# State-space scan over four time steps at a time instead of two, with the extra matrices made on GpSimd

## The edit

A "quad" (four pairs) takes the place of the duo, and four time steps are folded into one, so that the scan has 64 steps and there are 8 rounds instead of 16. There are four lags of input matrices and four of output matrices. Lags 0 and 1 are made as before; GpSimd makes lags 2 and 3 from them by one complex factor, in 16 small units for the output matrices (during mla and early mlp0) and 8 larger ones for the input matrices (in mlp0, between the fetches of modulation pieces). Each unit loads its part from DRAM and stores the product there. The DRAM store grows from 4 to 9 matrices of 1 MB. The first half of the matrices is loaded before the scan; the second half is loaded during the scan by SyncE's queue, into the places of the first. The products of input and output matrices within a fold, made once during mla before, are now made in each round. The diff, cut to its core:

```diff
-DUOS = PAIRS // 2
+QUADS = PAIRS // 4
+STEP = 4
+K4 = L // STEP
...
+        s5_store = nc.dram_tensor("s5_store", (9, P, 2048), F32, kind="Internal").ap()
...
+        s5B = mod[:, 0:4096].rearrange("p (s j r n) -> p s j r n", s=4, j=STEP, r=2)
+        s5C = operands[:, 4096:8192].rearrange("p (s j r n) -> p s j r n", s=4, j=STEP, r=2)
+        s5b0 = wide_row[:, :].rearrange("p (s r n) -> p s r n", s=4, r=2)
+        s5G = mod[:, 6976:7168].rearrange("p (s d c) -> p s d c", s=2, d=3)
...
+        def s5_fetch(eng, part, m0, m1, loaded):
+            cols, slots = slice(L * m0, L * m1), slice(m0 % 4, m0 % 4 + m1 - m0)
+            dst, n = (s5B, 4) if part == "B" else (s5C, 0)
+            for j in range(STEP):
+                eng.dma_start(dst[:, slots, j].rearrange("p s r n -> p s (r n)"),
+                              s5_store[n + j, :, cols].rearrange("p (s n) -> p s n", n=L)).then_inc(loaded, 16)
+            if part == "C":
+                eng.dma_start(s5b0[:, slots].rearrange("p s r n -> p s (r n)"),
+                              s5_store[8, :, cols].rearrange("p (s n) -> p s n", n=L)).then_inc(loaded, 16)
...
+                    for m in range(4, QUADS):
+                        sp.wait_ge(bu_ps, m - 3)
+                        if m > 4:
+                            sp.wait_ge(s5_loaded[1], 64 * (m - 4))
+                        s5_fetch(sp, "B", m, m + 1, s5_loaded[1])
+                        sp.wait_ge(x_used, m - 3)
+                        if m > 4:
+                            sp.wait_ge(s5_loaded[2], 80 * (m - 4))
+                        s5_fetch(sp, "C", m, m + 1, s5_loaded[2])
...
+                def inputs(j):
+                    if j == 0:
+                        pe.wait_ge(s5_loaded[0], 16 * 9)
+                    elif j >= 4:
+                        pe.wait_ge(s5_loaded[1], 64 * (j - 3))
+                    for r in range(2):
+                        for step in range(STEP):
+                            for q in range(4):
+                                a = 32 * q
+                                last = pe.matmul(ps[:, 4 + q, K4 * r:K4 * (r + 1)], s5B[a:a + 32, j % 4, 3 - step, r, :],
+                                                 uT[a:a + 32, j, K4 * step:K4 * (step + 1)], start=(step == 0), stop=(step == 3))
+                    last.then_inc(bu_ps, 1)
+                inputs(0)
+                for i in range(QUADS + 1):
+                    if i < QUADS:
                         pe.wait_ge(bu_rot, i + 1)
                         s = i % 2
-                        pe.matmul(ps[:, 4 + s, :], ident[:, :], rot_a[:, s, :], start=True, stop=False)
-                        pe.matmul(ps[:, 4 + s, :], ident[:, :], rot_b[:, s, :], start=False, stop=True).then_inc(w_ps, 1)
+                        pe.matmul(ps[:, s, :], ident[:, :], rot_a[:, s, :], start=True, stop=False)
+                        pe.matmul(ps[:, s, :], ident[:, :], rot_b[:, s, :], start=False, stop=True).then_inc(w_ps, 1)
+                        if i + 1 < QUADS:
+                            inputs(i + 1)
+                        if i == 0:
+                            pe.wait_ge(modb_out, 16)
+                        if i >= 2:
+                            pe.wait_ge(y_ok, i - 1)
+                        if i >= 4:
+                            pe.wait_ge(s5_loaded[2], 80 * (i - 3))
+                        for r in range(2):
+                            for q in range(4):
+                                a = 32 * q
+                                last = pe.matmul(ps[a:a + 32, 2 + i % 2, L:L + 96], s5b0[:, i % 4, r, a:a + 32],
+                                                 s5C[:, i % 4, 0:3, r, a:a + 32], start=(r == 0), stop=(r == 1))
+                        last.then_inc(s5p_ps, 1)
                     if i >= 1:
                         e = i - 1
-                        m = e // 2
-                        if e % 2 == 0:
-                            if m == 0:
-                                pe.wait_ge(modb_out, 16)
-                            if m >= 2:
-                                pe.wait_ge(y_ok, m - 1)
-                            pe.matmul(ps[:, 2 + m % 2, 0:P], s5G[:, m, :], uT[:, m, 0:P], start=True, stop=False)
+                        pe.wait_ge(s5t_ok, 13 + e + 1)
+                        for d in range(3):
+                            for q in range(4):
+                                a = 32 * q
+                                pe.matmul(ps[a:a + 32, 2 + e % 2, K4 * d:3 * K4], s5G[a:a + 32, e % 2, d, :], uT[a:a + 32, e, 0:K4 * (3 - d)],
+                                          start=(d == 0), stop=False)
                         pe.wait_ge(x_rot, e + 1)
-                        xs = (xa[:, e % 2, :], xb[:, e % 2, :])
-                        for q, (r, x) in enumerate((r, x) for r in range(2) for x in xs):
-                            for pp in range(2):
-                                a, n = 64 * (e % 2) + 32 * pp, pp * L + r * P
-                                pe.matmul(ps[a:a + 32, 2 + m % 2, 1:P], s5C[:, 0, m, r, a:a + 32], x[:, n:n + P - 1], start=False, stop=(q == 3))
-                        for q, (r, x) in enumerate((r, x) for r in range(2) for x in xs):
-                            for pp in range(2):
-                                a, n = 64 * (e % 2) + 32 * pp, pp * L + r * P
-                                last = pe.matmul(ps[a:a + 32, 2 + m % 2, P:L], s5C[:, 1, m, r, a:a + 32], x[:, n:n + P],
-                                                 start=(q == 0), stop=(q == 3))
+                        terms = [(r, x[:, e % 2, :]) for r in range(2) for x in (xa, xb)]
+                        for step in range(3):
+                            for n, (r, x) in enumerate(terms):
+                                for q in range(4):
+                                    a, k = 32 * q, P * q + K4 * r
+                                    pe.matmul(ps[a:a + 32, 2 + e % 2, K4 * step + 1:K4 * (step + 1)], s5C[:, e % 4, step + 1, r, a:a + 32],
+                                              x[:, k:k + K4 - 1], start=False, stop=(step == 2 and n == 3))
+                        for n, (r, x) in enumerate(terms):
+                            for q in range(4):
+                                a, k = 32 * q, P * q + K4 * r
+                                last = pe.matmul(ps[a:a + 32, 2 + e % 2, 3 * K4:L], s5C[:, e % 4, 0, r, a:a + 32],
+                                                 x[:, k:k + K4], start=(n == 0), stop=(n == 3))
                         last.then_inc(x_used, 1)
...
+            def a2_rows():
+                act.wait_ge(s5p_ps, 14)
+                act.activation(a2_row, ps[0:64, 6, 0:P], ACT.Copy).then_inc(s5t_ok, 1)
+                act.wait_ge(s5t_ok, 13)
+                act.dma_start(s5_rows, a2_row).then_inc(s5_kept[1], 16)
+            def a2_tables():
+                act.wait_ge(s5_kept[1], 32)
+                act.wait_ge(s5_kept[0], S5_C)
+                for ri in range(2):
                     for i in range(4):
-                        a = 32 * i
-                        last = act.activation(s5G[a:a + 32, 4 * b:4 * b + 4, a:a + 32],
-                                              ps[a:a + 32, 6 + b, :].rearrange("p (m n) -> p m n", m=4)[:, :, a:a + 32], ACT.Copy)
-                    last.then_inc(s5g_ok, 1)
+                        src = s5_rows[PAIRS * ri:PAIRS * (ri + 1), :].rearrange("(m i) n -> i m n", i=4)[i:i + 1]
+                        act.dma_start(a2_tab[ri][32 * i:32 * i + 32], src.to_broadcast([32, KT, P])).then_inc(s5_kept[2], 16)
...
+                def same_chunk(m):
+                    act.wait_ge(s5p_ps, 15 + m)
+                    if m >= 2:
+                        act.wait_ge(x_used, m - 1)
+                    act.activation(s5G[:, m % 2].rearrange("p d c -> p (d c)"), ps[:, 2 + m % 2, L:L + 96], ACT.Copy).then_inc(s5t_ok, 1)
...
+                for i in range(2, QUADS):
+                    if i < QUADS - 1:
                         whole_turns(i + 1)
                     table(i)
                     if i == 2:
                         hi(c + 6)
+                    same_chunk(i - 2)
...
+                            dve.wait_ge(s5p_pool, 29)
+                            for kept, n in zip(s5_kept, S5_LAST):
+                                dve.wait_ge(kept, n)
                             scale_vectors(2, AR[:, 1024:2048])
...
-                for i in range(DUOS + 1):
-                    if i == 2:
+                for i in range(QUADS + 1):
+                    if i == 1:
                         lo(c + 6)
-                    if i < DUOS:
+                    if i < QUADS:
                         s = i % 2
                         dve.wait_ge(bu_ps, i + 1)
                         dve.wait_ge(table_ok, i + 1)
                         cos, sin = tabs[i % 7][:, 0, :], tabs[i % 7][:, 1, :]
-                        bu, b = ps[:, bu_bank(i):bu_bank(i) + 2, 0:L].rearrange("p q (r k) -> p q r k", r=2), duo(rot_b[:, s, :])
```

(161 more changed lines are left out.)

111 lines of the change are left out of this document (46 added, 65 removed).

## The program it belongs to

```python
def s5_mixer(h, w_in, log_dt, a_re, a_im, b_re, b_im, c_re, c_im, d_skip, w_glu, b_glu, w_out):
    u = h @ w_in
    ...
    bu_re = jnp.einsum('blgc,gpc->blgp', u32, bb_re)
    bu_im = jnp.einsum('blgc,gpc->blgp', u32, bb_im)
    ...
    _, _, xr, xi = lax.associative_scan(combine, (a_re_t, a_im_t, bu_re, bu_im), axis=1)
    y = (jnp.einsum('blgp,gcp->blgc', xr, c_re) - jnp.einsum('blgp,gcp->blgc', xi, c_im))
    y = y + d_skip * u32
    g = jax.nn.gelu(y)
    z = g * jax.nn.sigmoid(g @ w_glu + b_glu)
    return z @ w_out
```

## Baseline

| what | value |
|---|---|
| median of 3 runs | 1715.4 us (1713.09 to 1719.66) |
| profiled execution, its own time | 1719.27 us |
| its span in the profile | 1717.4 us |
| TensorE matmul busy | 1635.5 us (95%) |
| VectorE busy | 1139.6 us (66%) |
| ScalarE busy | 837.8 us (49%) |
| GpSimd busy | 173.9 us (10%) |
| mean DMA rate | 195 GB/s, 335.51 MB in all |
| granted TensorE clock, mean | 0.972 |

### One profiled run, no edit

The page is one execution under the profiler, slowest core; times in us unless marked ns, Lnnn a source line. Parts: engine busy times, 40 slices in busy tenths (PEclk is TensorE's granted clock), DMA queues, the critical chain, the costliest instruction groups (busy, mean ns, idle before and its releaser), DMA issues.

```text
span 1717.4 us, 21416 instructions
## 1 busy us (share of the span) xinstructions
PE 1635.5 (95%) x8701; PEld 1345.3 (78%) x8701; DVE 1139.6 (66%) x1301; ACT 837.8 (49%) x1121; POOL 173.9 (10%) x283
## 2 busy tenths in 40 slices
PE   7788999998999999999999989999999999899998
PEld 3656798976787889878887868888788888678887
DVE  4788789887978865665547986444754556764554
ACT  3463455537544544454336855344644444753433
POOL 4430101027610300000000100000000000000000
PEclk9868999998999999999999989999999999999999
DMA  9748589862065666545654545555555555245551
GB/s 309 277 152 330 182 315 347 284 236 84 2 232 178 210 223 236 176 155 186 231 189 161 200 150 178 190 196 172 197 176 191 188 185 191 98 171 188 180 196 74
DMA packets 157387, 335.51 MB, mean 195 GB/s; under 512 B 18213, under 2 KB 58637, under 8 KB 156138
## 3 DMA queue, kind: packets, MB, share of 16 engines
q1 hardware_dynamic: 146598, 293.65, 49.9%
q0 software_dynamic: 9696, 37.29, 6.0%
q10 hardware_dynamic: 996, 3.20, 0.5%
HBM read 328.86 MB, written 6.83 MB: 195 GB/s over the span
## 4 chain that ended last, share of the span: by engine, by line
PE 79%; DVE 11%; ACT 4%; issue 3%; DMA 2%; POOL 1%; SPq 1%; DVEq 0%; ACTq 0%
PE ps L689 23%; PE ps L691 23%; PE ps L690 23%; DVE wlo L1893 2%; PE ps L780 2%; ACT whi L1306 1%; PE ps L1130 1%; PE ps L1124 1%; DMA operands<-in_mod_mix_w 1%; PE ps L1131 1%; PE ps L1146 1%; PE ps L1150 1%; PE ps L774 1%; DMA raw<-in_mlp_w 1%; DVE xlo L1898 1%
## 5 line engine op out<-in xcount | busy, mean ns | idle before, releaser
L1893 DVE TENSOR_TENSOR wlo<-raw,whi 128x2048 fp32r<-128x2048 f32 (+2 forms) x247 | 560.7, 2284 | 248.7 <-ACT whi L1306 247.8
L1306 ACT ACTIVATE whi<-raw 128x2048 fp32r<-128x2048 f32 (+2 forms) x244 | 462.3, 1908 | 280.7 <-PE ps L691 208.6
L689 PE MATMUL ps<-whi,xhi 128*128 128x512 f32 (+2 forms) x1052 | 402.5, 383 | 19.1 <-DVE xlo L1898 17.5
L691 PE MATMUL ps<-whi,xlo 128*128 128x512 f32 (+2 forms) x1052 | 398.1, 378 | 0.0
L690 PE MATMUL ps<-wlo,xhi 128*128 128x512 f32 (+2 forms) x1052 | 397.8, 378 | 0.0
L689 PE MATMUL ps<-whi,hhi 128*128 128x512 f32 x736 | 294.5, 400 | 7.3 <-DVE wlo L1893 5.5
L690 PE MATMUL ps<-wlo,hhi 128*128 128x512 f32 x736 | 288.7, 392 | 0.0
L691 PE MATMUL ps<-whi,hlo 128*128 128x512 f32 x736 | 288.4, 392 | 0.0
L689 PEld LDWEIGHTS ps<-whi,xhi 128*128 128x128 f32 x1052 | 200.2, 190 | 57.7 <-DVE xlo L1898 21.2
L691 PEld LDWEIGHTS ps<-whi,xlo 128*128 128x128 f32 x1052 | 200.0, 190 | 36.5
L690 PEld LDWEIGHTS ps<-wlo,xhi 128*128 128x128 f32 x1052 | 200.1, 190 | 34.8
(11 more groups left out here) (400 smaller groups left out, 1656.5 us busy)
## 6 DMA issues: line engine op xcount, KB each, us to landing
raw<-in_mlp_w SPq DMA_DIRECT2D x64, 1024.0 KB, 5.7
raw<-in_ffn_w_gate SPq DMA_DIRECT2D x44, 1024.0 KB, 5.0
raw<-in_ffn_w_up SPq DMA_DIRECT2D x44, 1024.0 KB, 5.1
raw<-in_ffn_w_down SPq DMA_DIRECT2D x44, 1024.0 KB, 4.9
mod<-in_mod_ffn_w POOLq DMA_DIRECT2D x16, 1024.0 KB, 6.2
mod<-in_mod_mix_w POOLq DMA_DIRECT2D x12, 1024.0 KB, 6.4
operands<-in_mod_mix_w SPq DMA_DIRECT2D x8, 1024.0 KB, 8.7
raw<-in_lru_w_in SPq DMA_DIRECT2D x8, 1024.0 KB, 5.1
```

Of the source, the lines that this page charges most:

```text
L689: pe.matmul(o, lh, rh, start=start, stop=False)
L691: return pe.matmul(o, ll, rh, start=False, stop=stop)
L1306: act.activation(whi[:, c % SPL, 0:n], raw[:, c % RAW, 0:n], ACT.Copy).then_inc(hi_done, 1)
L1893: dve.tensor_tensor(wlo[:, c % RAW, 0:n], raw[:, c % RAW, 0:n], whi[:, c % SPL, 0:n].bitcast(F32), ALU.subtract).then_inc(lo_done, 1)
```

## Timing with the edit

The kernel now needs 2.3% more time.

The changed kernel takes 1755.6 us (median of 4 runs, 1752.0 to 1760.0) against 1715.7 us (4 runs): a ratio of 1.0228, 95% interval 1.0210 to 1.0247. The change made the kernel slower by 40 us; 1698 us had been forecast. The profiled execution took 1759.98 us, its span is 1758.1 us against 1717.4 us before.

A forecast was written before the change was run, and what follows sets the result against it. TensorE was taken to bound the scan, with VectorE just behind. The scan's gain of 20 us, less 3 us for queued fetches, made net 17 us: 1698 us, range 1680 to 1716.

The forecast's parts named there:

- TensorE bounds the scan, and a round for four pairs takes 7.5 us: In the scan: TensorE busy 82.77 of 84 us, VectorE just behind; a quad's round takes about 7.5 us.
- The scan takes some 64 us, 20 us less: In the scan: eight rounds of about 7.5 us with the ends, some 64 us; 20 us less, all on the path.
- The first tables take more GpSimd instructions, which may start the scan a little later: At the scan's start: more GpSimd instructions for the first tables may delay it a little; no size given.
- What is paid elsewhere is late fetches of modulation pieces, 3 us: Mostly in mlp0: GpSimd's 24 units and about 8 MB of extra transfers; 3 us put on queued fetches.
- Pieces come late because the fetches queue behind the units: Mostly in mlp0: fetches of modulation pieces queue behind GpSimd's units; three buffers give some slack; 3 us.
- The strongest way to slower: In mlp0: long units make pieces or matrices late, a 30 us stall, with input matmuls at 68 ns; about 1735 us.

## Afterwards

### Why the prediction was wrong

The main cause of the outcome: GpSimd's new tensor operations in mlp0 stretched those of VectorE, because the two engines take turns. mlp0 took 212.0 us instead of 177.3. VectorE was busy for 178.5 us with work that took 155.4 us before, which is 23.0 of these 34.7 us; the other 11.7 are more idle time (33.5 us against 21.9), now mostly waits for late pieces of the modulation weights (22.8 us). TensorE waited 25.2 us for VectorE's splits of the hidden activations, for which it had not waited before. Behind the longest of these waits, 13.7 us, its granted clock was 0.50, the lower of its two levels, until some 4 us into its work; in all of mlp0 it was 0.94 instead of 1.00, and TensorE's own work took 182.6 us instead of 174.9.

In a variant of the changed kernel (the modulation fetches on SyncE's queue, the factor tables not loaded, 1754.4 us) the units' arithmetic alone was left out, with every load and store in place: VectorE fell back to 155.8 us and the kernel to 1728.8 us. With the arithmetic kept and the transfers left out, VectorE stayed at 178.5 us and the kernel at 1745.7 us; VectorE's idle time in mlp0 was then 23.1 us, no more than the 25.4 us without any units, so there the stretched operations alone made mlp0 20.7 us longer (201.6 us against 180.9, in a profiled execution of 1730.0 us). With no units at all and no loads of the factor tables, the changed kernel took 1714.3 us.

- **TensorE bounds the scan, and a round for four pairs takes 7.5 us.** Right. At the full clock late rounds took 7.0 to 8.2 us; the shortest has identity sums of 1.9 us (forecast 1.9), inputs of 1.95 (2.5), small products and outputs of 3.2 (3).
- **The scan takes some 64 us, 20 us less.** Near, where nothing disturbs it: 68.2 us with the units left out, 66.5 us with their arithmetic left out. In the changed kernel it took 74.7 us, mostly since TensorE was granted half its clock again in the second round, and for a short while in the fourth. This is 6 us of the second round, and then the like stretch of the kernel with 16 of the modulation fetches on SyncE's queue, where the clock was full; the granted clock is the third value from the end:

```profile
453.00:459.00 6.00, 6.00 (x64) 3.90 (x66) 1.91 (x6) 0.42 (x1) 4.33 (x10) 0.50 0.01 3
```

```profile
453.00:459.00 6.00, 4.87 (x100) 3.35 (x104) 4.77 (x16) 2.52 (x8) 5.64 (x14) 1.00 0.01 3
```

  The second round takes 12.8 us against 7.5 us, from one round's identity sums to the next's (452.07 to 464.88, and 454.13 to 461.62). TensorE had stood idle for 2.2 us before its identity sums in the slow case, but for 2.5 us where the clock was full. Why one execution fell back and another did not stays open.
- **The first tables take more GpSimd instructions, which may start the scan a little later.** Right, but left without a price, and it was 7.8 us. GpSimd made the first two tables in 18.5 us (409.5 to 428.0) instead of 13.5, as 32 short operations of 64 columns in place of 16 of 128. Engines that work in a fixed order then passed the delay on. Waits at the start of s5, before (374 to 400 us) and after (409 to 443 us):

```profile
PE ps L780 <- ACT work L1393: 3.7, 1, 3.7
ACT mod L1646 <- DVE mod L2326: 3.6, 2, 2.0
```

```profile
ACT mod L1698 <- DVE mod L2391: 10.9, 2, 6.4
...
PE ps L813 <- ACT work L1435: 9.0, 2, 7.9
...
DVE mod L2389 <- POOL mod L2628: 5.6, 2, 3.4
```

  ScalarE stood before its table work while the copies that TensorE needed were behind it, and TensorE idled for 7.9 us at one stroke.
- **What is paid elsewhere is late fetches of modulation pieces, 3 us.** Here the prediction failed: mlp0 paid 34.7 us. It read that VectorE was busy for 151.8 of 170 us there, and took from it only that a late piece would hurt; it did not ask what the units' arithmetic would take from VectorE. That sum could have been made beforehand, since GpSimd's operations of 128x512 took 1.1 and 1.4 us on average in the kernel before. A large unit's four operations take 1.3, 1.3, 0.75 and 0.75 us alone, so eight units take 33 us; the small ones that still lie in mlp0 take some 7 us. VectorE was busy for 155 of 177 us and had 22 us free; if the engines take turns, 40 us do not fit, and the rest, an estimate, lengthens the stage by 18 us or more. Leaving the arithmetic out of the variant made mlp0 22.4 us shorter. The Trainium skill's page "SBUF — State Buffer" (section "Who interferes with whom") says that a VectorE instruction with two SBUF inputs contends with a GpSimd instruction that reads SBUF, and calls the shared port pair an exclusive lock. The trace agrees: a VectorE accumulation of 1.28 us became 2.29 us beside a GpSimd product that had 1.2 us left.
- **Pieces come late because the fetches queue behind the units.** It happened: VectorE waited 15.1 us at one place, and in the profiled execution the chain that ended last runs through this wait. But it was not the main cause: with 16 of the fetches moved to another queue the kernel took 1757.5 us. VectorE then waited 13.0 us for another piece, whose fetch still stood behind GpSimd's smaller units, and it was busy for 183.0 us. Time in which it waited for a piece was time in which GpSimd ran without stretching it. What late pieces cost by themselves no run shows. Leaving out the loads of the factor tables gave 9 us. Of extra transfers the prediction counted about 8 MB; the profile shows 15.9 (351.4 MB against 335.5), and leaving out those of the units gave 8.7 us in one variant, with intervals that overlap.
- **The strongest way to slower.** It named mlp0 as the place and a stall of 30 us, and 1735 us for it (its terms add up to some 1740); the place was right. The loss in mlp0 was of that size, but its cause was another, the input matmuls were not slow, and the gain that was to set against it was 10 us instead of 20.

What stays open: about 8 us more after the scan. Some 1.7 us of it is VectorE writing four steps apart (a 128x512 split takes 1.1 us where it took 0.69, four times). Another 4 us lies in the 65 us that follow, and came in three of the seven changed kernels and not in the other four.

### What to carry to other kernels

GpSimd was no free place for elementwise work while VectorE was nearly full: add the time of GpSimd's two-input operations to VectorE's busy time in the same stretch, and take what passes the length of the stretch as lost (here 18 us by this sum, 22 us measured). A wait that the trace names is not yet the main cause: with the longest wait for a piece taken away the time did not move, since the engine that waited then waited 13.0 us at another piece and had more of its work stretched. After such an edit, look whether the waits are gone before the time is read as a verdict on them. When a loop gets fewer, larger rounds, price its first round too, since here the start gave back 7.8 us of what the rounds won.

### What the runs showed of the hardware

In the rows shown, VectorE's and GpSimd's two-input operations end in turn, 1.1 to 1.2 us apart, and VectorE's busy time in mlp0 grew by 23 us with no instruction added. Four groups of small matmuls on different columns ran at 15 ns an instruction (128 in 1.9 us, 63 or 64 columns wide), hardly more than the 14 ns at 32 columns in mla before the change (128 started within 1.8 us); the 64 input instructions, on four groups of rows and all 128 columns, took 30 ns each. Eight loads that spread rows over partitions occupied ScalarE's queue for 10.5 us (233.95 to 244.5), the later ones up to 4.4 us each to issue.
